# Gate applied as a per-partition scalar, one operation per head, in the sparse-attention stage of a two-layer decoder kernel

## The diff under test

The product of two reciprocals [128 x 2] with two gates [128 x 2], one VectorE operation on two SBUF operands, becomes two VectorE operations on [128 x 1], each with the gate of one head as the scalar operand of a tensor_scalar. The reciprocal ahead of it stays; there is no wait between the two new operations, and the second one releases ScalarE.

```diff
                 link(dve.reciprocal(rcp[:, k:k + 2], rsum[:, k:k + 2]))
-                dve.tensor_tensor(rcp[:, k:k + 2], rcp[:, k:k + 2], gate, ALU.mult).then_inc(w_ready, 1)
+                for g in range(2):
+                    ins = dve.tensor_scalar(rcp[:, k + g:k + g + 1], rcp[:, k + g:k + g + 1], gate[:, g:g + 1], None, ALU.mult)
+                ins.then_inc(w_ready, 1)
```

## The program it belongs to

```python
def window_attn(q, k, v, q_pos, k_pos):
    ...
    s = jnp.einsum('btgrd,bsgd->btgrs', qg, k).astype(jnp.float32) / math.sqrt(HEAD_DIM)
    ...
    p = jax.nn.softmax(jnp.where(m, s, NEG), axis=-1)
    o = jnp.einsum('btgrs,bsgd->btgrd', p.astype(v.dtype), v)
...
'n_g': jax.nn.sigmoid(n_g.reshape(b, t, NSA_HEADS, 3)),
...
o_nsa = jnp.sum(o_nsa3 * pr['n_g'][..., None].astype(o_nsa3.dtype), axis=-2)
```

## The kernel as it stood

| | |
|---|---|
| time, median of 3 runs | 1904.75 us (1897.15 to 1907.94) |
| profiled execution | 1901.49 us, span 1899.7 us |
| PE busy | 1741.6 us (92%) |
| VectorE busy | 879.5 us (46%) |
| ScalarE busy | 517.2 us (27%) |
| GpSimd busy | 567.9 us (30%) |
| granted TensorE clock, mean | 0.939 of full speed |

### One profiled run, no edit

One profiled execution on the slowest core, in us unless ns is written; L12 is line 12 of the kernel. 1 busy time (PEld: TensorE's weight loads), 2 busy tenths in 40 slices (PEclk: granted clock), 3 DMA queues, 4 the chain that ended last, 5 costly groups with the idle time before them and its releaser, 6 DMA issues. The chain is left out here.

```text
span 1899.7 us, 24949 instructions
## 1 busy us (share of the span) xinstructions
PE 1741.6 (92%) x9202; PEld 1395.9 (73%) x9202; DVE 879.5 (46%) x1705; ACT 517.2 (27%) x1309; POOL 567.9 (30%) x750
## 2 busy tenths in 40 slices
PE   6899978878889999999999998787889899999998
PEld 5788754445678888888877887444548788888887
DVE  4248265753454434343324645556435444444433
ACT  2112243546422201111111223354562221111102
POOL 0466111732122221222308451047112222121313
PEclk8899987989899999999999998788898999999999
DMA  6651041526422222222255113036281122222223
GB/s 213 222 178 45 1 125 57 203 108 228 106 89 89 89 84 75 76 78 88 89 192 208 67 45 100 25 124 242 81 251 46 45 89 89 89 89 89 89 89 134
DMA packets 107961, 210.25 MB, mean 111 GB/s; under 512 B 28160, under 2 KB 37168, under 8 KB 103360
## 3 DMA queue, kind: packets, MB, share of 16 engines
q1 hardware_dynamic: 92976, 141.52, 22.2%
q0 software_dynamic: 13824, 67.12, 10.1%
q10 hardware_dynamic: 1040, 0.00, 0.0%
HBM read 199.93 MB, written 17.06 MB: 114 GB/s over the span
## 5 line engine op out<-in xcount | busy, mean ns | idle before, releaser
L550 PE MATMUL ps<-xt,ring 128*128 128x260 f32 x1536 | 354.3, 390 | 8.8 <-DVE xt L708 8.8
L550 PEld LDWEIGHTS ps<-xt,ring 128*128 128x128 f32 x1536 | 294.8, 194 | 55.4 <-issue 9.9
L2197 ACT ACTIVATE scr<-ps 128x260 f32<-128x260 f32 x108 | 41.8, 387 | 355.9 <-PE ps L2093 229.3
L2197 ACT ACTIVATE tt<-ps 128x260 f32<-128x260 f32 x108 | 41.8, 387 | 354.9 <-PE ps L2093 236.2
L644 ACT ACTIVATE tt<-ps 128x520 f32<-128x520 f32 x48 | 28.9, 603 | 311.2 <-PE ps L550 311.2
L728 DVE TENSOR_REDUCE big<-tt 128x128 f32<-128x1024 f32 x32 | 61.0, 1932 | 104.8 <-POOL tt L789 55.9
L1509 DVE TENSOR_REDUCE small<-ps 128x1 f32<-128x512 f32 (+3 forms) x128 | 56.8, 485 | 94.3 <-PE ps L1353 94.3
L2139 POOL TENSOR_TENSOR x_fm<-x_fm,scr 128x260 f32<-128x260 f32 x60 | 50.7, 845 | 159.0 <-DVE scr L2352 54.1
L2139 POOL TENSOR_TENSOR x_fm<-x_fm,tt 128x260 f32<-128x260 f32 x58 | 47.9, 825 | 166.1 <-DVE tt L2352 71.2
L2029 PE MATMUL ps<-big,ring 128*128 128x260 f32 x384 | 92.4, 383 | 0.0
L2039 PE MATMUL ps<-big,ring 128*128 128x260 f32 x384 | 92.3, 383 | 0.0
(11 more groups left out here) (430 smaller groups left out, 3562.9 us busy)
## 6 DMA issues: line engine op xcount, KB each, us to landing
ring<-in_w_up SPq DMA_DIRECT2D x16, 2048.0 KB, 8.2
ring<-in_w_down SPq DMA_DIRECT2D x16, 2048.0 KB, 7.8
ring<-in_w_in SPq DMA_DIRECT2D x15, 2048.0 KB, 8.9
ring<-in_state_win_k SPq DMA_DIRECT2D x2, 2048.0 KB, 8.3
ring<-in_state_win_v SPq DMA_DIRECT2D x2, 2048.0 KB, 12.1
ring<-in_w_out SPq DMA_DIRECT2D x4, 1024.0 KB, 6.6
ring<-in_w_out SPq DMA_DIRECT2D x8, 512.0 KB, 9.4
out_s_win_k<-in_state_win_k SPq DMA_DIRECT2D x2, 2044.0 KB
```

The lines of the kernel that those rows point to most:

```text
L550: ins = pe.matmul(self.ps[:, 2 * (u % 2) + half, 0:H], w[:, k, f * P:(f + 1) * P], self.xtv[:, k, half * H:(half + 1) * H], start=(k == 0) ...
L2197: act.activation(tmp(u, j), bank(u, 0), ACT.Copy).then_inc(done, 1)
```

## Forecast, written ahead of the run

The prediction took each attention step as a chain through all engines, with PE's own work filling most of the time; 6 us of felt delay less 3 us of stalls gave +3 us, 1908 us, range 1897 to 1919.

## Timing with the edit

Run time stayed within half a per cent, up by 0.32%.

The kernel after took 1911.71 us (median of 14 runs, 1907.17 to 1921.2) against 1906.85 us of the kernel before beside it (14 runs, 1896.93 to 1917.6): ratio 1.0032, 95% interval 1.0016 to 1.0048, that is 6.1 us more (3.1 to 9.2). The ratio is taken over all runs of both kernels and is not the quotient of the two medians, which lie 4.9 us apart; the differences further down are such ratios too. The profiled execution is 1912.87 us with a span of 1911.1 us, the mean granted clock 0.935.

What follows compares the result with a forecast made beforehand.

Steps and rivals of the forecast that it cites:

- no change: Whole kernel: time within 0.5% of before, forecast 1908 us, chance 0.66; faster by over 0.5% 0.12, slower 0.22.
- 0.40 us for two scalar operations: VectorE's gate: a pair, a little overlapped, takes about 0.4 us against 0.16 us undisturbed, 16 us more over 64 steps.
- ScalarE's next exponential: Prompt attention step: the gate's delay reaches ScalarE's scaling, then the exponential right behind it; about 0.12 us felt in the step shown.
- 0.13 us of slack: ScalarE in the step shown: scaling ends at 458.03, exponential starts at 458.16; other steps have more slack.
- The estimate of 0.1 us in all 64 steps, 6 us: Prompt attention: delay of the longer gate that is felt, 0.1 us a step, 6 us in all.
- a quarter of that, 3 us: VectorE's product: of 11.9 us of stall removed, a quarter counted as on the path, 3 us saved.
- The prediction's reason: Behind the stall shown, the scaling started only at 382.63, held by other ScalarE work; only a quarter of stalls counted.
- The mechanism of the stall itself: VectorE's product is held until GpSimd's long product ends (381.36 against 381.34); an operation with one tensor input should not be.
- +3 us: Whole kernel: sum of 6 us of felt delay and 3 us of removed stalls on the path.

## Looking back

### Why the prediction was right in sum, and where its steps were off

**The outcome.** The forecast was 1908 us and no change; the kernel takes 6.1 us more (3.1 to 9.2), 0.3%, and so stays within half a per cent. The main cause is the longer gate, felt mostly in the tiles of short keys: with the gate left out the kernel was 5.1 us faster (2.3 to 8.2), with four more scalar operations in each step it took 15.6 us more (10.9 to 20.4), and with the change made in the two tiles of 256 and 128 keys alone 5.1 us more (1.5 to 9.0). With the change in the two long tiles alone it took 2.1 us more (-1.0 to 5.0), which can't be told from nothing.

**What the pair costs.** The prediction took 0.40 us for two scalar operations, 0.25 us more than the product. The pair takes 0.33 to 0.34 us, 0.17 us more: one takes 0.209 us, and the second starts 0.13 us behind the first. This term was too large.

**Where the delay is felt.** The prediction put it on ScalarE's next exponential, behind the scaling, with 0.13 us of slack in the step that it showed and more in others. That route was wrong: in the 256-key step that was traced in both kernels the exponential starts 1.43 us after the reciprocal in both. The delay goes through PE. Scaling, transposes, value products and the next pair's scores follow each other, and the value products come once for two pairs of heads. So one step feels all of the 0.17 us (3.51 to 3.68 us at the full granted clock) and the next one nothing (2.75 and 2.76 us). With 512 keys nothing is felt: the first eight steps of layer 2 take 58.42 us before, 58.39 after, and 58.42 with four more scalar operations in each step. The estimate of 0.1 us in all 64 steps, 6 us, was therefore too much for this mechanism: the steps that grew at the same granted clock in both traces add up to 1.1 us in layer 1 and 1.3 us in layer 2, and PE's whole wait for the scaling rose from 14.1 to 17.5 us.

**What the stalls were worth.** The product on two SBUF operands stalls under GpSimd's long products, 11.8 us in all, and the prediction counted a quarter of that, 3 us, as given back. The runs show no gain: with one scalar operation (no stalls, the second head's gate left out) the kernel took 2.3 us more than before (-0.4 to 5.0), and with the product and its stalls kept and one scalar operation behind it 3.4 us more (0.2 to 6.5), no more than the change itself. The prediction's reason was that ScalarE was held by other work behind a stall. That is so in the step that it showed, where the scaling started 1.27 us after the product had ended, but not in most: in eight of the 14 stalled steps the scaling started within 0.07 us of the end of the stalled product, so the stall did hold it up. What takes the gain away is GpSimd: behind 11 of the 14, VectorE forms the next reciprocal right after a reduction of GpSimd's products. Its wait for GpSimd ahead of these reductions rose from 7.0 to 16.8 us when the stalls went, and it was 7.0 to 8.0 us in the three kernels that keep them, 14.7 to 17.7 us in four that do not; with four more scalar operations it was 11.2 us. So 9.8 of the 11.8 us became waiting for GpSimd. A small part may have been given back: the first eight steps of layer 1 took 59.20 us before, where GpSimd waited 0.28 and 0.66 us for that reduction, and 58.40 us after, without these two waits. But with the stalls kept there, and the change in the short tiles alone, they took 58.46 us.

The mechanism of the stall itself was read rightly: it ends with GpSimd's operation (one product began at 380.14 and ended at 381.36, GpSimd's operation at 381.34), and the scalar form passes under it in 0.34 us. The Trainium skill, page "SBUF — State Buffer", section "Who interferes with whom", says that a VectorE instruction with two SBUF inputs contends with a GpSimd instruction that reads SBUF, and not with one that only writes it. The traces agree on both: 1.22 us under a product of GpSimd, 0.16 us under a memset.

The kernel before, a gate product under GpSimd's memset:
```profile
394.82 3.53 POOL L1923 MEMSET tt<- 128x4096 f32 x1
394.95 0.16 DVE L1494 TENSOR_TENSOR small<-small,gates 128x2 f32<-128x2 f32 x1
```

**How the sum came out near.** The forecast added 6 us felt and took off 3 us given back. The traces show 2.4 to 3.4 us felt and next to nothing given back. Two terms that were too large cancelled, so that +3 us agrees with the longer steps is luck; the rest of the 6.1 us was not in the sum at all.

**What stays open.** The longer steps and PE's wait give 2.4 to 3.4 us; the time gives 6.1 (3.1 to 9.2). What lies between them goes with the granted clock, which the prediction did not have. Its mean over the timed runs was 0.9358 and 0.9354 for the kernel before (29 runs on one chip, 23 on another) and 0.9383 without the gate. It was 0.9331 after, 0.9337 with the product kept and one operation added, 0.9326 with the change in the short tiles alone and 0.9325 with four more operations; with the change in the long tiles alone it was 0.9343 and with one scalar operation 0.9354. Among the 29 runs of the kernel before, 0.001 less of it goes with about 1.2 us more time. By that, 0.0027 less goes with 3.3 us, which leaves 2.8 us for the longer steps; this is an estimate from how clock and time go together, not a proof of what drives which. One step of the 128-key tile took 4.69 us at 1.00 and 6.19 us at 0.72. But the kernel without the gate showed that same fall in its profile and was the fastest, and with the change in the long tiles alone that step, whose instructions are those of the kernel before, took 5.97 us at 0.71. That later PE work in these tiles lets the clock fall more often is argued from the means, not shown.

### What to carry to other kernels

Before a stall is removed, look at what ends the step in which it lies, not only at its first consumer. Here the stall held up the next engine and was still worth next to nothing, because the step ended with a third engine, and most of the freed 11.8 us came back as waiting for that one. A small delay on a chain was felt here only where PE's next work stood right behind it; check each shape of step by itself, since here the long keys hid 0.66 us and every second step with short keys did not hide 0.17 us. Two scalar operations instead of one product made VectorE no busier in sum, and the kernel slower.

### What the hardware showed beyond that

Two scalar operations on 128x1, with no wait between them, take 0.33 to 0.34 us, though each lasts 0.209 us: the second starts 0.13 us behind the first. Behind a product on 128x2 the scalar operation started 0.08 us after the product did. With an immediate in place of the scalar operand from SBUF, an operation of the kernel before on 64x1, so on half the partitions, takes 0.145 us:
```profile
397.78 0.14 DVE L1788 TENSOR_SCALAR small<-small 64x1 f32<-64x1 f32 x1
```
So a tiny operation with its scalar from SBUF is dearer here than the product of two SBUF operands, 0.16 us, where nothing stalls that product.
